# A hybrid attention layer: the inputs also laid out turned by the host, no transposes of them on TensorE

## The chip, the cores and the metric

The kernel runs on 1 core of one Trainium2 chip. The metric is device microseconds (us) of a launch, lower is better. The kernel before took 451.17 us, the median of 3 runs (449.64 to 451.46).

## The reference

One decoder layer for 256 tokens of width 2048 and 256 memory tokens, all in fp32. Two RMS norms at the input are the part that this change touches:

```python
def rmsnorm(x, g):
    y = xf * lax.rsqrt(jnp.mean(xf * xf, axis=-1, keepdims=True) + EPS)
    return (y * g.astype(jnp.float32)).astype(x.dtype)

h = rmsnorm(x, norm_g)                  # 256 x 2048
z = h @ w_in                            # 2048 x 6144
q_a, k_a, v_a, g_a, u_p, g_p, q_m, g_m = jnp.split(z, IN_OFFSETS, axis=-1)
y_a = moba_attention(q_a, k_a, v_a) * jax.nn.silu(g_a)      # here: plain causal, 8 heads x 128
y_p = multiscale_pool(u_p, w_pool, pool_scale) * jax.nn.silu(g_p)
mem_h = rmsnorm(mem, mem_norm_g)        # 256 x 2048
mk, mv = jnp.split(mem_h @ w_mem_kv, 2, axis=-1)            # 2048 x 1024
y_m = memory_attention(q_m, mk, mv) * jax.nn.silu(g_m)      # 4 heads x 128
out = rmsnorm(x + jnp.concatenate([y_a, y_p, y_m], axis=-1) @ w_out, final_norm_g)
```

With 256 tokens and blocks of 256 keys there is one block, so no block is chosen. The factor 1/rms belongs to a token, the gain `g` to a channel.

## The kernel before, in words

All projections are one stream of 144 **pieces**. The weights stand in 18 groups of 512 columns (`MK` and `MV` from w_mem_kv, then `Q0, Q1, K0, K1, V0, V1, GA0, GA1, U, GP, QM, GM` from w_in, then 4 groups of w_out), and each group has 8 pieces of 256 rows (2 tiles `kt` of 128) x 512 columns, 512 KB. Piece n is piece a = n mod 8 of group g = n // 8; MK is n = 0 to 7, MV is 8 to 15, Q0 begins at n = 16.

The products are exact to about fp32: every fp32 operand is split in a high part (rounded to float32r by ScalarE) and a low part (the rest, by VectorE), and TensorE multiplies high by high, high by low, low by high. A piece is 8 pairs of matmuls where the rows of the result are features (`rows_are_features`, L342 and L344), or 12 matmuls of 512 columns where they are tokens (`rows_are_tokens`, L357 to L359).

Each engine has its program written out by hand, in a loop over n; there is no scheduler. The engines are tied by semaphores:

- SP loads piece n into slot n mod 8 of `w_raw`. The first 8 have no wait, later ones wait for `lo_done`, that is until the slot was split.
- ACT (ScalarE) does `split_hi(n + 4)` at step n, after TensorE finished piece n (`piece_used`), since `w_hi` and `w_lo` have 4 slots. DVE (VectorE) does `split_lo(n + 4)` at its step n, after ACT's half.
- TensorE waits before piece n for `lo_done`.

The input side, which the change touches: memory is loaded by rows into `mem_nat` in 8 DMAs of 256 columns, each ahead of the weight piece of the same number. TensorE turns it (`turn_input`, L328, 4 transposes for each 256 channels) into PSUM. ACT and DVE multiply it with the norm's gains, which were turned to columns too (L419, L469), and split it into `memT` (L544, L701), in ACT's program always one step after `split_hi`. So `memT` holds memory without 1/rms. The squares of memory and of x are summed by ACT (L536); `mean_square` on DVE and a power on POOL (GpSimd, L297) make 1/rms. DVE multiplies the values of memory with it at evacuation (L710); for the keys, where tokens stand along the free dimension, TensorE spreads 1/rms over all partitions (`diag` times ones, L473, after piece 9) and POOL multiplies. x is loaded by rows (`x_nat`, L255), multiplied with 1/rms by rows on DVE (L810), and turned in two lots of 16 transposes after pieces 11 and 13.

Of the kernel before, what the change touches and what calls it, by code (L numbers as in the profile page):

```python
# [58 lines left out]
SQUARE_STEPS = {1: (0,), 2: (1,), 3: (2,), 4: (3,), 6: (4, 5), 7: (6,), 8: (7,)}  # L59
# [3 lines left out]
def build(nc, x, mem, norm_g, mem_norm_g, w_in, w_mem_kv, w_pool, pool_scale, w_out, final_g, out):  # L63
    with ExitStack() as ctx:
# [17 lines left out]
        mem_nat = sb("mem_nat", [P, TH, D], F32, early)  # L82
        x_nat = sb("x_nat", [P, TH, D], F32, early)
# [18 lines left out]
        early = ExitStack()  # L102
        probs = sb("probs", [P, NF, 2 * S], F32, early)
# [10 lines left out]
        kept = ExitStack()  # L114
        diag = sb("diag", [P, TH, P], F32, kept)
        mem_rstd = sb("mem_rstd", [P, 1, M], F32, kept)
        kept.close()
# [9 lines left out]
        mem_rows = sb("mem_rows", [KT, P])  # L127
        x_rows = sb("x_rows", [KT + NF, P])
        mem_cols = sb("mem_cols", [P, KT])
        x_cols = sb("x_cols", [P, KT + NF])  # L130
# [19 lines left out]
        mem_rows_landed = sem("mem_rows_landed")  # L150
        x_rows_landed = sem("x_rows_landed")
        wp_landed = sem("wp_landed")
        mem_landed = [sem(f"mem_landed{i}") for i in range(PPG)]
        x_landed = [sem(f"x_landed{i}") for i in range(TH)]
# [10 lines left out]
        rows_turned = sem("rows_turned")  # L165
        cols_ready = sem("cols_ready")
# [74 lines left out]
        def _(sp):  # L241
            for a in range(PPG):

                c = slice(a * MC, (a + 1) * MC)
                sp.dma_start(mem_nat[:, :, c], mem[0, :, c].rearrange("(h p) d -> p h d", p=P)).then_inc(mem_landed[a], 16)
                if a == 0:
                    sp.dma_start(w_raw[:, 0, 0], kv_dram[0, 0, :, 0]).then_inc(first_landed, 16)
                    sp.dma_start(w_raw[:, 0, 1], kv_dram[0, 0, :, 1]).then_inc(landed[0], 16)
                else:
                    sp.dma_start(w_raw[:, a], kv_dram[0, a]).then_inc(landed[a], 16)  # L250
# [5 lines left out]
            sp.dma_start(wp[:, :, :], w_pool[0].rearrange("g c d -> c g d")).then_inc(wp_landed, 16)  # L256
# [21 lines left out]
        def _(pool):  # L278
# [20 lines left out]
            pool.wait_ge(spread_read, 1)  # L299
# [22 lines left out]
        def _(pe):  # L322
            def turn_input(nat, i, kts, bank):

                for kt in kts:
                    for h in range(TH):
                        c = kt % 2 * S + h * P
                        t = pe.transpose(ps[:, bank + kt // 2 % 4, c:c + P], nat[:, h, kt * P:(kt + 1) * P], ident[:, :])  # L328
                    if kt % 2:
                        t.then_inc(turned, 1)  # L330

            def rows_are_features(n, moving):
# [84 lines left out]
            pe.wait_ge(mem_rows_landed, 16)  # L417
            pe.wait_ge(consts_ready, 3)
            pe.transpose(ps[:, 0, 0:KT], mem_rows[:, :], ident[0:KT, 0:KT]).then_inc(rows_turned, 1)  # L419
            for b in range(2):  # L420
                pe.wait_ge(mem_landed[b], 16)
                turn_input(mem_nat, 0, range(2 * b, 2 * b + 2), 4)
                keep_warm(4)

            for n in range(PIECES):
# [10 lines left out]
                if a == 0 and g == Q0:  # L436
                    pe.wait_ge(turned_lo, KT)
                if g == MK:
                    pe.wait_ge(turned_lo, a + 1)
                if g == MK and a == 0:  # L440
                    pe.wait_ge(cols_ready, 1)
                if g == MV and a == 0:
                    pe.wait_ge(turned_lo, PPG)
# [17 lines left out]
                if g == MK and a + 2 < PPG:  # L461
                    pe.wait_ge(mem_landed[a + 2], 16)
                    if a >= 2:
                        pe.wait_ge(turned_lo, a - 1)
                    turn_input(mem_nat, 0, range(2 * a + 4, 2 * a + 6), 4)
                if g == MV and a == 1:
                    pe.wait_ge(turned_lo, PPG)
                    pe.wait_ge(x_rows_landed, 32)
                    pe.transpose(ps[:, 7, M:M + KT + NF], x_rows[:, :], ident[0:KT + NF, 0:KT + NF])  # L469

                    pe.wait_ge(diag_ready, 1)
                    for h in range(TH):
# [35 lines left out]
        def _(act):  # L508
            def split_hi(n):
# [6 lines left out]
                if n == 0:  # L516
                    act.wait_ge(first_landed, 16)
                    act.activation(w_hi[:, 0, 0], w_raw[:, 0, 0], ACT.Copy).then_inc(first_hi, 1)
                    act.wait_ge(landed[0], 16)
                    act.activation(w_hi[:, 0, 1], w_raw[:, 0, 1], ACT.Copy).then_inc(hi_done, 1)  # L520
                    return
# [3 lines left out]
            def square_input(k):  # L525

                if k < 4:
                    i, nat, c, h = 0, mem_nat, k // 2, k % 2
                    for b in range(PPG // 2 * c, PPG // 2 * (c + 1)):
                        act.wait_ge(mem_landed[b], 16)  # L530
                else:
                    i, nat, h, c = 1, x_nat, k // 2 - 2, k % 2
                    act.wait_ge(x_landed[h], 16)
# [348 lines left out]
```

## Time and profile before

| | |
|---|---|
| median of 3 runs | 451.17 us |
| span of the profiled execution | 448.5 us |
| PE busy | 438.1 us (98%) |
| DVE, ACT, POOL busy | 258.7, 217.3, 26.3 us |
| moved by DMA | 85.58 MB, mean 191 GB/s |

The span runs from the first to the last instruction of one execution under the profiler; the runs also hold what lies around it. The page has no separate time for that execution, so 451.17 - 448.5 = 2.67 us stands for what lies around the span. PE is TensorE's matmuls, PEld its weight loads, which run beside them. A matmul's duration in a row overlaps the next one's; the pace of TensorE is the distance from start to start.

### The profile page before, as it was taken

What the parts mean: (1) busy time and instruction counts of PE and PEld (TensorE: products, weight loads), DVE (VectorE), ACT (ScalarE), POOL (GpSimd) and SP (SyncE); (2) the same over time, 40 slices, a digit from 0 to 9 for tenths busy, and PEclk for the clock granted to TensorE, in tenths of its full rate; (3) what the DMA queues carried; (4) which work ended last, traced back from release to release, by engine and by line L of the source; (5) the groups of instructions that cost most, each with busy time, mean ns of one, the idle gap of its engine ahead of it and who ended that gap; (6) DMA issues with size and microseconds to landing.
All of it is one profiled execution on the core that took longest, in us unless ns stands there. A gap on an engine that the chain in (4) does not pass through costs nothing.

```text
span 448.5 us, 6133 instructions
## 1 busy us (share of the span) xinstructions
PE 438.1 (98%) x2324; PEld 375.7 (84%) x2324; DVE 258.7 (58%) x278; ACT 217.3 (48%) x296; POOL 26.3 (6%) x48
## 2 busy tenths in 40 slices
PE   8999999999999999999999999999999999999992
PEld 8888788888888888888888888888888888888882
DVE  3776974545454546736737475947565474648622
ACT  5887643434343433645554544355464544447311
POOL 1002000000000000000011010002000100211200
PEclk9999999999999999999999999999999999999998
DMA  8999455565657576454538966474636356665022
GB/s 257 382 402 369 122 182 187 164 211 159 217 151 215 159 223 193 116 169 137 175 107 270 381 188 193 128 241 148 213 120 190 103 184 224 187 188 187 3 94 94
DMA packets 43857, 85.58 MB, mean 191 GB/s; under 512 B 2708, under 2 KB 5304, under 8 KB 43192
## 3 DMA queue, kind: packets, MB, share of 16 engines
q1 hardware_dynamic: 43328, 82.06, 57.3%
q10 hardware_dynamic: 504, 3.16, 1.8%
q8 instruction: 18, 0.29, 0.3%
q14 instruction: 7, 0.06, 0.0%
HBM read 83.12 MB, written 2.10 MB: 190 GB/s over the span
## 4 chain that ended last, share of the span: by engine, by line
PE 91%; issue 3%; DVE 2%; ACT 1%; DMA 1%; SPq 0%; POOL 0%; POOLq 0%; DVEq 0%; ACTq 0%
PE ps L342 36%; PE ps L344 18%; PE ps L359 10%; PE ps L357 10%; PE ps L358 10%; PE ps L328 2%; DMA mem_nat<-in_mem 1%; ACT squares L536 1%; DVE x_nat L810 1%; PE ps L374 1%; PE ps L403 1%; PE ps L399 1%; PE ps L369 1%; PE ps L389 1%; ACT w_hi L523 0%
## 5 line engine op out<-in xcount | busy, mean ns | idle before, releaser
L690 DVE TENSOR_TENSOR w_lo<-w_raw,w_hi 128x1024 fp32r<-128x1024 f32 x139 | 177.2, 1281 | 136.2 <-ACT w_hi L523 135.5
L342 PE MATMUL ps<-xT,w_hi 128*128 128x512 f32 x640 | 226.7, 399 | 0.0
L523 ACT ACTIVATE w_hi<-w_raw 128x1024 fp32r<-128x1024 f32 x139 | 146.4, 1058 | 154.3 <-PE ps L344 95.9
L344 PE MATMUL ps<-xT,w_lo 128*128 128x256 f32 x640 | 179.2, 280 | 0.0
L342 PEld LDWEIGHTS ps<-xT,w_hi 128*128 128x128 f32 x640 | 120.2, 188 | 29.0
L344 PEld LDWEIGHTS ps<-xT,w_lo 128*128 128x128 f32 x640 | 120.8, 189 | 0.2
L359 PE MATMUL ps<-w_hi,yT 128*128 128x512 f32 x112 | 43.6, 389 | 0.0
L358 PE MATMUL ps<-w_lo,yT 128*128 128x512 f32 x112 | 43.6, 389 | 0.0
L357 PE MATMUL ps<-w_hi,yT 128*128 128x512 f32 x112 | 43.6, 389 | 0.0
L357 PE MATMUL ps<-w_hi,xT 128*128 128x512 f32 x64 | 25.4, 397 | 0.0
L359 PE MATMUL ps<-w_hi,xT 128*128 128x512 f32 x64 | 24.9, 390 | 0.0
L358 PE MATMUL ps<-w_lo,xT 128*128 128x512 f32 x64 | 24.9, 389 | 0.0
L359 PEld LDWEIGHTS ps<-w_hi,yT 128*128 128x128 f32 x112 | 21.0, 188 | 4.4
L358 PEld LDWEIGHTS ps<-w_lo,yT 128*128 128x128 f32 x112 | 21.0, 188 | 4.4
L357 PEld LDWEIGHTS ps<-w_hi,yT 128*128 128x128 f32 x112 | 21.0, 188 | 4.3
L342 PE MATMUL ps<-memT,w_hi 128*128 128x512 f32 x64 | 23.5, 407 | 0.0
L608 ACT ACTIVATE part_b<-ps 128x1024 f32<-128x1024 f32 x11 | 11.3, 1024 | 18.4 <-PE ps L344 18.4
L344 PE MATMUL ps<-memT,w_lo 128*128 128x256 f32 x64 | 18.0, 281 | 0.0
L308 POOL TENSOR_TENSOR gate<-gate,att 128x1024 f32<-128x1024 f32 x4 | 9.6, 2402 | 121.4 <-ACT part_b L649 121.4
L582 ACT ACTIVATE squares<-x_res 128x512 f32<-128x512 f32 x8 | 5.1, 632 | 22.5 <-DVE x_res L849 15.2
L342 PEld LDWEIGHTS ps<-memT,w_hi 128*128 128x128 f32 x64 | 12.0, 188 | 2.9 <-DVE memT L701 0.3
L359 PEld LDWEIGHTS ps<-w_hi,xT 128*128 128x128 f32 x64 | 12.0, 188 | 2.6
(132 smaller groups left out, 373.1 us busy)
## 6 DMA issues: line engine op xcount, KB each, us to landing
w_raw<-in_w_in SPq DMA_DIRECT2D x96, 512.0 KB, 4.0
w_raw<-in_w_out SPq DMA_DIRECT2D x32, 512.0 KB, 4.8
w_raw<-in_w_mem_kv SPq DMA_DIRECT2D x15, 512.0 KB, 11.8
mem_nat<-in_mem SPq DMA_DIRECT2D x8, 256.0 KB, 7.7
x_nat<-in_x SPq DMA_DIRECT2D x2, 1024.0 KB, 14.4
x_res<-in_x ACTq DMA_DIRECT2D x2, 1024.0 KB, 8.7
out<-x_res SPq DMA_DIRECT2D x6, 256.0 KB, 3.0
fg<-in_final_norm_g ACTq DMA_DIRECT2D x1, 1024.0 KB, 13.6
```

What stands on the lines that cost most here:

```text
L308: pool.tensor_tensor(gate[:, :, :], gate[:, :, :], att[:, i % 2], ALU.mult).then_inc(gate_att, 1)
L328: t = pe.transpose(ps[:, bank + kt // 2 % 4, c:c + P], nat[:, h, kt * P:(kt + 1) * P], ident[:, :])
L342: pe.matmul(acc, hi[:, t, f * P:(f + 1) * P], moving[:, kt], start=(kt == 0), stop=(kt == KT - 1), skip_group_check=True)
L344: m = pe.matmul(acc[:, 0:S], lo[:, t, f * P:(f + 1) * P], moving[:, kt, 0], start=False, stop=(kt == KT - 1), skip_group_check=True)
L357: pe.matmul(acc, stationary[:, kt, 0, tok], hi[:, t, :], start=(kt == 0), stop=False)
L358: pe.matmul(acc, stationary[:, kt, 0, tok], lo[:, t, :], start=False, stop=False)
L359: m = pe.matmul(acc, stationary[:, kt, 1, tok], hi[:, t, :], start=False, stop=(kt == KT - 1))
L369: m = pe.matmul(ps[:, b, h * M:(h + 1) * M], qmT[:, f, h * P:(h + 1) * P], mkT[:, f, :], start=True, stop=True)
L523: act.activation(halves_of(n)[0], w_raw[:, n % RAW], ACT.Copy).then_inc(hi_done, 1)
L582: act.activation(squares[:, 0:c.stop - c.start], x_res[:, h, c], ACT.Square, scale=D ** -0.5, accum_out=ssq[:, h, i:i + 1]).then_inc(sq_do ...
L608: act.activation(part_b[:, :, :], ps[:, bank0(g):bank0(g) + NF, S:2 * S], ACT.Copy, scale=FACTOR.get(g, 1.0)).then_inc(part_b_ready, 1)
L690: dve.tensor_tensor(lo, w_raw[:, n % RAW], hi.bitcast(F32), ALU.subtract).then_inc(lo_done, 1)
```

## The change

The host now gives, beside x and memory by rows, both turned: `x_t` and `mem_t`, with 128 channels on the partitions, 16 tiles `kt` and 256 tokens along the free dimension. The three gain vectors come as one block of columns (`columns`, 128 x 36). The weights are laid out by the host so that a piece is one block of 512 KB, in which each partition's two tiles (4 KB) stand together; before, it was two rows of 2 KB.

On the chip the transposes of memory, of x and of the gains go. Memory is split from the turned copy as before, without 1/rms. Memory's rows are loaded at step 20 and squared at steps 24 to 27; 1/rms of memory is spread after piece 50 and then multiplied into keys (POOL) and values (DVE, a new in-place pass). The rows of x are loaded only to be squared (ahead of the weights of pieces 5 and 6, squared at steps 5 to 8); its 1/rms is spread by TensorE after piece 9, and DVE multiplies the turned x in place (`scale_x`, 8 times 128 x 512), one part a step from step 10 on, before the split of that part. The first piece now starts with one tile: ACT's queue loads its first weight half, and TensorE waits for memory tile by tile. The matmuls of the 144 pieces are the same. Of the matmuls on ones ahead of the first piece (L412), the 7 at the start stay and the two lots of 4 go.

The diff, cut:

```diff
-SQUARE_STEPS = {1: (0,), 2: (1,), 3: (2,), 4: (3,), 6: (4, 5), 7: (6,), 8: (7,)}
+SQUARE_STEPS = {5: (0,), 6: (1,), 7: (2,), 8: (3,), 24: (4,), 25: (5,), 26: (6,), 27: (7,)}
+X_FIRST = PPG + 2
@@ SP
-            for a in range(PPG):
-                c = slice(a * MC, (a + 1) * MC)
-                sp.dma_start(mem_nat[:, :, c], mem[0, :, c].rearrange("(h p) d -> p h d", p=P)).then_inc(mem_landed[a], 16)
...
+            sp.dma_start(mem_t_raw[:, 0], mem_t[:, 0]).then_inc(mem_first_landed, 16)
+            sp.dma_start(w_raw[:, 0, 1], kv_dram[0, 0, :, 1]).then_inc(landed[0], 16)
+            sp.dma_start(mem_t_raw[:, 1], mem_t[:, 1]).then_inc(mem_landed[0], 16)
+            for a in range(1, PPG):
+                sp.dma_start(mem_t_raw[:, TPP * a:TPP * (a + 1)], mem_t[:, TPP * a:TPP * (a + 1)]
+                             ).then_inc(mem_landed[a], 16)
+                sp.dma_start(w_raw[:, a], kv_dram[0, a]).then_inc(landed[a], 16)
+                if a in (4, 5):
+                    sp.dma_start(rows[:, a - 4], x_dram[a - 4]).then_inc(rows_landed[a - 4], 16)
             for a in range(PPG):
                 sp.wait_ge(lo_done, a + 1)
                 sp.dma_start(w_raw[:, a], kv_dram[1, a]).then_inc(landed[a], 16)
-                if a in (1, 2):
-                    sp.dma_start(x_nat[:, a - 1], x_dram[a - 1]).then_inc(x_landed[a - 1], 16)
+                sp.dma_start(x_t_raw[:, TPP * a:TPP * (a + 1)], x_t[:, TPP * a:TPP * (a + 1)]
+                             ).then_inc(x_landed[a], 16)
@@ TensorE
+            def spread_rstd(bank):
+                for h in range(TH):
+                    m = pe.matmul(ps[:, bank, h * P:(h + 1) * P], ones[:, :], diag[:, h], start=True, stop=True)
+                m.then_inc(spread, 1)
...
-                if g == MK and a + 2 < PPG:
-                    pe.wait_ge(mem_landed[a + 2], 16)
-                    if a >= 2:
-                        pe.wait_ge(turned_lo, a - 1)
-                    turn_input(mem_nat, 0, range(2 * a + 4, 2 * a + 6), 4)
                 if g == MV and a == 1:
...
                     pe.wait_ge(diag_ready, 1)
+                    spread_rstd(7)
+                if g == V0 and a == 2:
+                    pe.wait_ge(diag_ready, 2)
+                    spread_rstd(3)
@@ ScalarE
+            def mem_to_hi(kts):
+                for kt in kts:
+                    if kt == 0:
+                        act.wait_ge(mem_first_landed, 16)
+                    elif kt == 1 or kt % TPP == 0:
+                        act.wait_ge(mem_landed[kt // TPP], 16)
+                    act.activation(memT[:, kt, 0], mem_t_raw[:, kt], ACT.Copy,
+                                   scale=cols[:, MEM_GAIN + kt:MEM_GAIN + kt + 1]).then_inc(mem_hi, 1)
...
                 if g == MK and a + 2 < PPG:
-                    turned_to_hi(memT, 0, a + 2, 4)
+                    mem_to_hi((2 * a + 4, 2 * a + 5))
@@ VectorE
+            def scale_x(b):
+                dve.wait_ge(x_landed[b], 16)
+                own = x_t_raw[:, 2 * b:2 * b + 2]
+                dve.tensor_tensor(own, own, x_rstd[:, :, :].to_broadcast([P, 2, S]), ALU.mult).then_inc(scaled, 1)
...
+                if n == X_FIRST:
+                    dve.wait_ge(spread, 1)
+                    dve.tensor_copy(x_rstd[:, 0, :], ps[:, 7, 0:S]).then_inc(spread_read, 1)
+                    dve.wait_ge(spread_read, 1)
+                if X_FIRST <= n < X_FIRST + PPG:
+                    scale_x(n - X_FIRST)
                 if n == 0:
                     split_lo(3)
                 for m in pieces_to_split(n):
                     split_lo(m)
-                if g == MK and a == 5:
-                    mean_square(0)
-                if g == MK and a == 6:
-                    dve.wait_ge(rstd_ready, 1)
...
+                if X_FIRST <= n < X_FIRST + PPG:
+                    x_to_lo(n - X_FIRST)
+                if n == X_FIRST - 1:
+                    mean_square(0)
+                    spread_diag(0)
@@ host
+    def turned(a):
+        return a[0].T.reshape(KT, P, S).transpose(1, 0, 2)
+    def pieces(w):
+        return w[0].reshape(PPG, TPP, P, -1, COLS).transpose(3, 0, 2, 1, 4)
```

The order in which the instructions stand changes at three places.

SP's queue at the start of the program, before: memory and weights take turns, the rows of x (`x_nat`) come behind the weights of pieces 8 and 9.

```order
L245 DMA mem_nat<-in_mem 128x2x256
L250 DMA w_raw<-in_w_mem_kv 128x2x512
L253 DMA w_raw<-in_w_mem_kv 128x2x512 [waits lo_done] x2
L255 DMA x_nat<-in_x 128x2048
L253 DMA w_raw<-in_w_mem_kv 128x2x512 [waits lo_done]
L255 DMA x_nat<-in_x 128x2048
L253 DMA w_raw<-in_w_mem_kv 128x2x512 [waits lo_done] x5
```

The same queue after, from the weights of piece 4 (the second row) on; `rows` are the rows of x.

```order
L246 DMA mem_t_raw<-in_mem_t 128x512
L248 DMA w_raw<-in_w_mem_kv 128x1024
L250 DMA rows<-in_x 128x2048
L246 DMA mem_t_raw<-in_mem_t 128x512
L248 DMA w_raw<-in_w_mem_kv 128x1024
L250 DMA rows<-in_x 128x2048
L246 DMA mem_t_raw<-in_mem_t 128x512
L248 DMA w_raw<-in_w_mem_kv 128x1024
L246 DMA mem_t_raw<-in_mem_t 128x512
L248 DMA w_raw<-in_w_mem_kv 128x1024
L253 DMA w_raw<-in_w_mem_kv 128x1024 [waits lo_done]
```

The rows of x moved ahead of the weights of pieces 5, 6 and 7.

DVE around the norm's sum before: `ms_in` (L694, L695) stands after the split of piece 9 and `diag` after that of piece 10; the three splits in the last row are those of pieces 11 to 13.

```order
L690 TENSOR_TENSOR w_lo<-w_raw,w_hi 128x1024 [waits hi_done]
L694 TENSOR_REDUCE ms_in<-ssq_in 128x2 [waits squared]
L695 TENSOR_SCALAR ms_in<-ms_in 128x2 [waits dve_self]
L690 TENSOR_TENSOR w_lo<-w_raw,w_hi 128x1024 [waits hi_done]
L799 TENSOR_SCALAR diag<-ident,rstd_in 128x128 [waits rstd_ready]
L799 TENSOR_SCALAR diag<-ident,rstd_in 128x128
L723 SCALAR_TENSOR_TENSOR mkT<-ps,part_b 128x1024 [waits part_b_ready,piece_used]
L690 TENSOR_TENSOR w_lo<-w_raw,w_hi 128x1024 [waits hi_done] x3
```

The same place after; the three splits in the second row are again those of pieces 11 to 13.

```order
L722 SCALAR_TENSOR_TENSOR mkT<-ps,part_b 128x1024 [waits part_b_ready,piece_used]
L663 TENSOR_TENSOR w_lo<-w_raw,w_hi 128x1024 [waits hi_done] x3
L667 TENSOR_REDUCE ms_in<-ssq_in 128x2 [waits squared]
L668 TENSOR_SCALAR ms_in<-ms_in 128x2 [waits dve_self]
L704 TENSOR_SCALAR diag<-ident,rstd_in 128x128 [waits rstd_ready]
L704 TENSOR_SCALAR diag<-ident,rstd_in 128x128
L794 COPY x_rstd<-ps 128x256 [waits spread]
L691 TENSOR_TENSOR x_t_raw<-x_t_raw,x_rstd 128x512 [waits x_landed0,spread_read]
```

The norm's sum and `diag` moved behind the split of piece 13. On PE the matmuls on `diag` (L473, now L326) stay where they were, after piece 9.

ACT's program after, from the split of piece 5 on: the pair of memory tiles of piece 4 stands behind it, that of piece 5 behind the split of piece 6. It was so before too, with `turned_to_hi` in the place of `mem_to_hi`.

```order
L490 ACTIVATE w_hi<-w_raw 128x1024 [waits landed5,piece_used]
L515 ACTIVATE memT<-mem_t_raw,cols 128x256 [waits mem_landed4]
L515 ACTIVATE memT<-mem_t_raw,cols 128x256
L490 ACTIVATE w_hi<-w_raw 128x1024 [waits landed6,piece_used]
L515 ACTIVATE memT<-mem_t_raw,cols 128x256 [waits mem_landed5]
L515 ACTIVATE memT<-mem_t_raw,cols 128x256
L490 ACTIVATE w_hi<-w_raw 128x1024 [waits landed7,piece_used]
```

What moved here is only what the pair is made from.

## Rows read from the trace of the kernel before

**Rows 1.** Stretches: length; busy by engine; PEclk, DMA share, GB/s.

```profile
61.06:441.50 380.44, 379.34 (x2001) 325.12 (x1999) 213.49 (x208) 173.83 (x223) 19.98 (x14) 1.00 0.56 174
```

**Rows 2.** PE in order of time: start, duration; Q0 begins in the last row.

```profile
8.12 0.47 PE L342 MATMUL ps<-memT,w_hi 128*128 128x512 f32 x1
...
30.85 0.40 PE L342 MATMUL ps<-memT,w_hi 128*128 128x512 f32 x1
...
33.68 0.40 PE L357 MATMUL ps<-w_hi,memT 128*128 128x512 f32 x1
...
45.20 0.39 PE L359 MATMUL ps<-w_hi,memT 128*128 128x512 f32 x1
46.55 1.94 PE L328 MATMUL ps<-ident,x_nat 128*128 128x128 f32 x16 [0.97 <-DVE x_nat L810]
48.25 0.48 PE L357 MATMUL ps<-w_hi,memT 128*128 128x512 f32 x1
...
61.06 0.39 PE L342 MATMUL ps<-xT,w_hi 128*128 128x512 f32 x1
```

**Rows 3.** ACT in order of time: the splits of pieces 4, 5 and 7.

```profile
15.01 1.06 ACT L523 ACTIVATE w_hi<-w_raw 128x1024 fp32r<-128x1024 f32 x1 [1.12 <-DMA w_raw<-in_w_mem_kv]
15.98 0.82 ACT L544 ACTIVATE memT<-ps,mem_cols 128x256 fp32r<-128x256 f32 x2
17.12 1.06 ACT L523 ACTIVATE w_hi<-w_raw 128x1024 fp32r<-128x1024 f32 x1 [0.32 <-DMA w_raw<-in_w_mem_kv]
...
22.84 1.06 ACT L523 ACTIVATE w_hi<-w_raw 128x1024 fp32r<-128x1024 f32 x1 [0.18 <-DMA w_raw<-in_w_mem_kv]
```

**Rows 4.** DVE and PE in order of time, around the start of piece 3.

```profile
17.25 0.87 DVE L701 SCALAR_TENSOR_TENSOR memT<-ps,mem_cols,memT 128x256 fp32r<-128x256 f32 x2
...
18.17 0.50 PE L342 MATMUL ps<-memT,w_hi 128*128 128x512 f32 x1
```

**Rows 5.** The rows of x: first issue on SP, and from issue to landing.

```profile
14.69 0.98 SPq L255 DMA_DIRECT2D x_nat<-in_x  x1
...
DMA to landing us min/median/max: 13.3/14.4/15.6
```

**Rows 6.** Three stretches, columns as in rows 1.

```profile
12.00:22.00 10.00, 9.96 (x61) 8.62 (x61) 8.31 (x11) 8.30 (x15) 0.00 (x0) 1.00 1.07 382
22.00:28.00 6.00, 6.00 (x40) 5.33 (x38) 4.30 (x7) 5.58 (x10) 0.00 (x0) 1.00 1.04 413
30.00:44.00 14.00, 14.00 (x69) 11.54 (x68) 9.67 (x15) 10.16 (x15) 2.57 (x3) 1.00 1.05 374
```

**Rows 7.** PE in order of time: the spreading of 1/rms after piece 9.

```profile
38.92 0.39 PE L359 MATMUL ps<-w_hi,memT 128*128 128x512 f32 x1
39.24 0.23 PE L469 MATMUL ps<-ident,x_rows 20*128 20x20 f32 x1
39.40 0.71 PE L473 MATMUL ps<-diag,ones 128*128 128x128 f32 x4
39.87 0.48 PE L357 MATMUL ps<-w_hi,memT 128*128 128x512 f32 x1
```

**Rows 8.** DVE in order of time: `diag`; split of piece 13, then the norm.

```profile
33.28 0.48 DVE L799 TENSOR_SCALAR diag<-ident,rstd_in 128x128 f32<-128x128 f32 x2
...
40.56 1.23 DVE L690 TENSOR_TENSOR w_lo<-w_raw,w_hi 128x1024 fp32r<-128x1024 f32 x1 [0.76 <-ACT w_hi L523]
41.70 0.15 DVE L694 TENSOR_REDUCE ms_in<-ssq_in 128x2 f32<-128x4 f32 x1
...
42.87 3.54 DVE L810 TENSOR_SCALAR x_nat<-x_nat,rstd_in 128x1024 f32<-128x1024 f32 x2 [0.41 <-POOL rstd_in L297]
```

**Rows 9.** PE's first matmuls, its last one, and a stretch behind it.

```profile
1.00 3.36 PE L412 MATMUL ps<-ones 128*128 128x128 f32 x14 [1.00 <-POOL ones L279]
...
5.37 1.05 PE L412 MATMUL ps<-ones 128*128 128x128 f32 x8
...
440.01 0.39 PE L359 MATMUL ps<-w_hi,yT 128*128 128x512 f32 x1
...
445.00:446.00 1.00, 0.00 (x0) 0.00 (x0) 0.00 (x0) 0.00 (x0) 0.00 (x0) 0.81 1.10 326
```

More of the change, by code:

```diff
@@ L102, in build @@
         early = ExitStack()
+        rows = sb("rows", [P, TH, D], F32, early)
+        early.close()
+        early = ExitStack()
         probs = sb("probs", [P, NF, 2 * S], F32, early)
@@ L126, in build @@
         ones = sb("ones", [P, P])
[L127 to L130, printed above, removed]
+        diag = sb("diag", [P, TH, P])
+        x_rstd = sb("x_rstd", [P, 1, S])
+        mem_rstd = sb("mem_rstd", [P, 1, M])
+        cols = sb("cols", [P, 2 * KT + NF])
         wp = sb("wp", [P, NF, P])
@@ L515, in split_hi, with split_first_hi @@
                     act.wait_ge(piece_used, n - 2 * SPLIT + 1)
-                if n == 0:
+                act.wait_ge(landed[n % RAW], 16 * (n // RAW + 1))
+                act.activation(halves_of(n)[0], w_raw[:, n % RAW], ACT.Copy).then_inc(hi_done, 1)
+            def split_first_hi(t):
+                if t == 0:
                     act.wait_ge(first_landed, 16)
                     act.activation(w_hi[:, 0, 0], w_raw[:, 0, 0], ACT.Copy).then_inc(first_hi, 1)
+                else:
                     act.wait_ge(landed[0], 16)
@@ L520, in split_hi @@
                     act.activation(w_hi[:, 0, 1], w_raw[:, 0, 1], ACT.Copy).then_inc(hi_done, 1)
-                    return
-                act.wait_ge(landed[n % RAW], 16 * (n // RAW + 1))
-                act.activation(halves_of(n)[0], w_raw[:, n % RAW], ACT.Copy).then_inc(hi_done, 1)
[L525 to L533, printed above, removed]
-                if k:
-                    act.wait_ge(squared, k)
-                act.activation(squares[:, 0:D // 2], nat[:, h, c * D // 2:(c + 1) * D // 2], ACT.Square,
-                               accum_out=ssq_in[:, i, h, c:c + 1]).then_inc(squared, 1)
@@ new lines, in x_to_lo, with spread_diag @@
+            def x_to_lo(b):
+                dve.wait_ge(x_hi, b + 1)
+                for kt in (2 * b, 2 * b + 1):
+                    m = dve.scalar_tensor_tensor(out=xT[:, kt, 1], in0=x_t_raw[:, kt],
+                                                 scalar=cols[:, X_GAIN + kt:X_GAIN + kt + 1],
+                                                 in1=xT[:, kt, 0].bitcast(F32), op0=ALU.mult, op1=ALU.subtract)
+                m.then_inc(x_lo, 1)
+            def spread_diag(i):
+                dve.wait_ge(rstd_ready, i + 1)
+                for h in range(TH):
+                    m = dve.tensor_scalar(diag[:, h], ident[:, :], rstd_in[:, i, h:h + 1], None, ALU.mult)
+                m.then_inc(diag_ready, 1)
@@ L775, in _ @@
             dve.wait_ge(table_loaded, 1)
-            dve.wait_ge(rows_turned, 1)
-            dve.tensor_copy(mem_cols[:, :], ps[:, 0, 0:KT]).then_inc(cols_ready, 1)
-            for b in range(2):
-                turned_to_lo(memT, 0, b, 4)
-                split_lo(b)
+            dve.wait_ge(consts_ready, 3)
+            dve.wait_ge(cols_landed, 16)
+            mem_to_lo((0,))
+            split_first_lo(0)
+            mem_to_lo((1,))
+            split_first_lo(1)
+            mem_to_lo((2, 3))
+            split_lo(1)
             split_lo(2)
```

214 lines of the change are left out of this document (97 added, 117 removed).

## The prediction, made before the changed kernel ran

> **What bounds the kernel now.** I read the stretches first, to see which engine is full and where. From 61.06 us, where group Q0 begins, to the last matmul TensorE is busy 379.34 of 380.44 us, at a granted clock of 1.00 (2.4 GHz), while DVE and ACT are busy 213 and 174 us [rows 1]. The change alters nothing that TensorE does there but one pair of small matmuls. So the question is when Q0 starts. Whatever moves that start moves the end by as much.
>
> TensorE in order of time up to Q0 [rows 2] shows where 61.06 us come from. MK starts at 8.12 and takes 33.68 - 8.12 = 25.56 us. Its piece 7, with nothing between its matmuls, takes 33.68 - 30.85 = 2.83 us; 8 of them are 22.64, and the other 2.92 us are the six lots of transposes of memory. MV takes 27.38 us. A piece of it is 12 matmuls; from 33.68 to 38.92 lie 23 distances, 0.228 us each [rows 2, 7], so a piece is 2.73 and eight are 21.8. The rest is the spreading (0.63 us, from 39.24 to 39.87 [rows 7]) and two lots of 16 transposes of x; the first, with its wait for DVE, spans 45.20 + 0.23 to 48.25 = 2.8 us.
>
> So some 7.5 us in front of Q0, and up to 2.5 us of an earlier start, look free to take. Two other views say they are not. ACT in order of time [rows 3] shows that it waited for weights before the splits of pieces 4, 5 and 7. The split of piece 4 began at 15.01 the moment its weights were there, then ACT split the memory tiles of piece 3 (15.98, 0.82 us), DVE took their low part (17.25, 0.87 us), and TensorE began piece 3 at 18.17, 0.05 us later [rows 4]. MK thus already ran on the heels of the transfers: piece 3 could start 18.17 - 15.01 = 3.16 us after the weights of piece 4 had landed. The same order on ACT ties piece 4 to the weights of piece 5, and piece 5 to those of piece 6. The DMA share is 1.04 to 1.07 from 12 to 28 us [rows 6]: the transfer engines are full.
>
> **The transfers of MK.** I count megabytes up to and with a piece's weights in SP's queue: memory 0.262 each, weights 0.524 each, half of x's rows 1.05. Piece 4: 5 x 0.786 = 3.93 before, and 3.93 after. Piece 5: 4.72 before, 5.77 after, as the first half of x stands ahead. Piece 6: 5.50 before, 7.60 after. Piece 7: 6.29 and 8.39. When would 7.60 MB have landed before? 4.72 MB were there at 17.1 (the split of piece 5 [rows 3]). The first half of x's rows, 8.39 MB deep in the queue, was issued at 14.69 and took at least 13.3 us: 28.0 [rows 5]. Between them 3.67 MB in 10.9 us, 0.337 MB per us (piece 7's weights, 6.29 MB at 22.84, came 1.1 us behind this line). 7.60 MB give 17.1 + 2.88 / 0.337 = 25.65 us. Piece 5 could start 3.16 us later, at 28.8.
>
> Against this stands that rows in DRAM get longer: weights 4 KB instead of 2, memory 2 KB instead of 1, x's rows stay 8 KB. The stretch 22 to 28 us, in which x's 8 KB rows moved among others, reached 413 GB/s, that of 30 to 44 us with weights alone 374 [rows 6]: 10% more. Not all of it will reach the piece that is waited for, since a DMA is there only with the slowest of its engines. Bounds: nothing, or 15%. I take 8%, near the measured 10%: from about 1 us, the first issue, (25.65 - 1) / 1.08 + 1 = 23.8 us for the weights of piece 6.
>
> A rule speaks against this. The Trainium skill (DMA: Bandwidth & Descriptors, Specifications) puts the smallest transfer that reaches line rate at 512 B, so that rows of 2 KB would already be at full rate and 4 KB bring nothing. By the rule the sum is the lower bound of the gain, 454.2 us; rows 6, 413 against 374 GB/s, don't agree with it.
>
> So piece 5 starts at 23.8 + 3.16 = 27.0, three pieces of 2.83 follow, and MK ends at 35.45 instead of 33.68. The earlier start of piece 0 is absorbed in waits ahead of pieces 1, 3, 4 and 5: 3.93 MB stand ahead of piece 3 as before. Saving the six lots of transposes (2.92 us) only makes TensorE wait longer.
>
> **The norm of x.** On DVE the sum of squares and `diag` now stand behind the split of piece 13. That split needs ACT's split of piece 13, which waits until TensorE has finished piece 9. TensorE wants `diag` right after piece 9. So it stands still for a whole chain that starts with its own last matmul: end of that matmul 0.39 [rows 7], ACT's split 1.06 [rows 3], DVE's split until the reduction starts 1.14, reduction until DVE's first operation with 1/rms 1.17 (POOL's power lies in it), `diag` 0.48 [rows 8], handing over 0.05 [rows 4]. Sum 4.29 us; without a wait the next matmul comes 0.32 us after the last one's start [rows 7]. A stall of 4.0 us. Nothing else runs on TensorE then, and queued behind it are pieces 10 and on. Before, `diag` was ready 5.6 us early (33.28 + 0.48 against 39.40 [rows 7, 8]). Nothing is early enough to soften the stall, since the chain begins at TensorE itself, however late MK ends.
>
> MV then is 21.8 + spreading 0.47 (39.40 to 39.87 [rows 7]) + 4.0 = 26.3 us, where it was 27.38: the transposes of x and their wait go, and the stall takes nearly all of it. Q0 starts at 35.45 + 26.3 = 61.75.
>
> **The rest.** DVE gets scale_x, 8 times 128 x 512. I price it as half of the 128 x 1024 subtraction, 0.62 us (bounds: 0.4 and the full 1.23). A step from 10 to 17 is then 1.23 + 0.87 + 0.62 = 2.7 us beside a piece of 2.73; a split is wanted only three pieces after its step begins, so the lag that gathers, with MV's evacuation 1 to 2 us, costs nothing. At the upper bound 8 x 0.6 = 5 us of lag would just eat those three pieces. The low part of x's part b is due at piece 16 + b and made at step 10 + b: six pieces of cover. ACT's pairs keep their 0.82 us. Squares of memory at steps 24 to 27 and its two extra DMAs of 1.05 MB run at a DMA share near 0.56 [rows 1]: hidden. The second spreading, after piece 50, adds 0.47 us on TensorE. Its `diag` is made at step 31, long before. The keys' and values' multiplications run on POOL and DVE three pieces ahead of the first waiter: nothing.
>
> **Sum.** Q0 0.69 us later, plus 0.47: 1.16 us. Profiled span 448.5 + 1.2 = 449.7; with the 2.67 us around it, 452.3 us against the median of 451.17.
>
> **The rivals.**
>
> *No gain from longer rows.* Weights of piece 6 at 25.65, piece 5 at 28.8, MK ends at 37.3, Q0 at 63.6: 2.54 + 0.47 = 3.0 us, 454.2. For it: piece 7's weights came behind my line. Against: 413 GB/s.
>
> *The gap lowers TensorE's clock.* Its first 14 matmuls took 3.36 us, 240 ns each, later ones of the same shape 1.05 us for 8, 131 ns [rows 9]: the engine began at about half pace and had the full one by 5.37, some 4.4 us after its start. If the stall sent it back, it would lose some 2 us again, with pieces 10 and 11 at the lower of the two levels (1.2 GHz): 454.3 us. It decides once the granted clock falls inside the gap. Against it: after the last matmul's end at 440.40 the clock was still 1.00 until 445; 0.81 between 445 and 446 puts the fall near 445.6, 5.2 us on [rows 9], and the gap is about 3.9. The Trainium skill (TensorE: Matmul & The Clock Gate, Why this matters for your kernels) warns of idle gaps between bursts of matmuls because the clock then drops back to half. By that rule alone, 454.3.
>
> *The transfers don't bind.* With piece 0 at about 5.7 (an estimate: 8.12 less the two lots of matmuls on ones and the transposes) and no waits in MK, Q0 starts at 5.7 + 22.6 + 26.3 = 54.6, and the time is 445.2. Piece 5 at 19.8 would need 7.60 MB landed by 16.7, 484 GB/s from 1 us on, and no row shows more than 413. Being faster by 0.5% needs them by 20.4, 392 GB/s landed, where before it was near 0.31 MB per us. It could only be so if the transfers of x did not hold up those behind them.
>
> **Chances.** Forecast 0.5 (own range 451.0 to 453.5: gain of 15% to 3% from the rows), lower clock 0.2, no gain 0.2, transfers don't bind 0.08, and 0.02 for a lag of DVE that costs. 0.5% is 2.26 us, about what a measurement of this kernel tells from no change: faster is below 448.9, slower above 453.4. Faster takes the fourth case, 0.08. Slower takes nearly all of the second and most of the third, with a little of the first: 0.36. Same 0.56. The range, 449.9 to 455.9, takes in both slower cases with 1.6 us for their sizes, and leaves the fast one out.
>
> **What would show it.** No L328 rows; TensorE idle in front of pieces 3 to 5, put down to DVE's `memT`, with ACT waiting for `w_raw` there; the weights of piece 6 split near 24. One gap of about 4 us after piece 9 that ends with `diag`, with split, reduction, power and `diag` in a row behind ACT. Granted clock 1.00 behind it. Q0 near 61.7, and 379 to 380 us from there to the last matmul. I would be wrong if MK's pieces followed each other without gaps, if `diag` came before piece 9 ended, or if DVE held up pieces 14 to 19.

## The result and the profile after

The changed kernel takes 453.53 us, the median of 4 runs (452.95 to 454.34), against 450.65 for the kernel before on the same chip (4 runs, 449.64 to 451.46). The measured ratio is 1.0079, 95% interval 1.0062 to 1.0097; the quotient of the two medians is 1.0064. It is slower, by under 1%. The profiled execution took 454.34 us, of which 452.2 are its span: 3.7 us more than the span before.

PE in order of time up to Q0, to be laid beside [rows 2, 4, 7]; in brackets the idle time before a row and what ended it:

```profile
7.02 0.77 PE L340 MATMUL ps<-memT,w_hi 128*128 128x512 f32 x1 [2.66 <-DVE w_lo L673]
...
7.80 0.63 PE L340 MATMUL ps<-memT,w_hi 128*128 128x512 f32 x1
...
8.44 0.63 PE L340 MATMUL ps<-memT,w_hi 128*128 128x512 f32 x1
...
12.92 0.40 PE L340 MATMUL ps<-memT,w_hi 128*128 128x512 f32 x1
...
13.28 0.40 PE L340 MATMUL ps<-memT,w_hi 128*128 128x512 f32 x1
...
22.09 0.50 PE L340 MATMUL ps<-memT,w_hi 128*128 128x512 f32 x1 [1.03 <-DVE memT L683]
...
26.55 0.50 PE L340 MATMUL ps<-memT,w_hi 128*128 128x512 f32 x1 [1.41 <-DVE memT L683]
...
35.13 0.40 PE L355 MATMUL ps<-w_hi,memT 128*128 128x512 f32 x1
...
40.37 0.39 PE L357 MATMUL ps<-w_hi,memT 128*128 128x512 f32 x1
44.75 1.23 PE L326 MATMUL ps<-diag,ones 128*128 128x128 f32 x4 [3.98 <-DVE diag L704]
45.62 0.77 PE L355 MATMUL ps<-w_hi,memT 128*128 128x512 f32 x1
46.20 0.63 PE L356 MATMUL ps<-w_lo,memT 128*128 128x512 f32 x1
46.62 0.63 PE L357 MATMUL ps<-w_hi,memT 128*128 128x512 f32 x1
...
64.34 0.39 PE L340 MATMUL ps<-xT,w_hi 128*128 128x512 f32 x1
```

The reader sees three things: TensorE waits in front of pieces 4 (22.09) and 5 (26.55) for the split of memory; it stands still for 3.98 us behind piece 9; and behind that gap its matmuls follow each other at 0.43 us, not 0.23. Q0 starts at 64.34 instead of 61.06. A fourth is easy to miss: TensorE stood idle for 2.66 us before its first piece, and until 12.9 a pair of matmuls takes 0.64 us there (7.80 to 8.44), not 0.36 (12.92 to 13.28). That delays no later piece: the wait of 1.03 us in front of piece 4 is left even so.

ACT in order of time, the splits of the weights of pieces 4, 5 and 6, beside [rows 3]:

```profile
14.49 1.06 ACT L490 ACTIVATE w_hi<-w_raw 128x1024 fp32r<-128x1024 f32 x1 [0.95 <-DMA w_raw<-in_w_mem_kv]
15.46 0.89 ACT L515 ACTIVATE memT<-mem_t_raw,cols 128x256 fp32r<-128x256 f32 x2
18.93 1.06 ACT L490 ACTIVATE w_hi<-w_raw 128x1024 fp32r<-128x1024 f32 x1 [2.58 <-DMA w_raw<-in_w_mem_kv]
...
23.38 1.06 ACT L490 ACTIVATE w_hi<-w_raw 128x1024 fp32r<-128x1024 f32 x1 [2.59 <-DMA w_raw<-in_w_mem_kv]
```

The weights of pieces 5 and 6 are 4.4 us apart, where 2.1 lay between those of 4 and 5 before: the rows of x stand between them. Each of TensorE's two waits ends 3.2 us after such a split.

The chain that ended last, behind piece 9 (start, duration, what), beside [rows 8]:

```profile
40.80 1.06 ACT w_hi L490
41.89 1.22 DVE w_lo L663
43.47 0.72 POOL rstd_in L297
44.21 0.49 DVE diag L704 x2
44.75 1.23 PE ps L326 x4
```

ACT's split begins at the end of piece 9, and everything follows one by one up to TensorE.

Stretches (length, busy by engine, then PEclk, DMA share, GB/s), beside [rows 1, 9]:

```profile
43.00:44.00 1.00, 0.00 (x0) 0.00 (x0) 0.35 (x3) 0.00 (x0) 0.53 (x1) 0.82 1.05 418
44.00:45.00 1.00, 0.25 (x1) 0.26 (x2) 0.48 (x2) 0.00 (x0) 0.17 (x1) 0.50 1.00 397
...
50.00:51.00 1.00, 1.00 (x5) 0.78 (x4) 0.00 (x0) 0.10 (x1) 0.00 (x0) 0.76 0.00 0
...
64.34:443.75 379.41, 379.41 (x2004) 325.59 (x2003) 220.51 (x223) 180.31 (x236) 23.20 (x16) 1.00 0.54 180
446.00:447.00 1.00, 0.00 (x0) 0.00 (x0) 0.52 (x2) 0.46 (x1) 0.45 (x1) 0.71 0.00 0
```

A granted clock of 0.82 in a stretch of 1 us is 0.64 us at 1.00 and the rest at 0.50: it fell to the lower level (1.2 GHz) at 43.6, inside the gap, and came back near 50.5 (0.76 in the stretch from 50). From Q0 to the start of the last matmul TensorE is busy all the time, as before.

### The profile page after: what moved, and what is told of

Same layout as the page of the kernel before. It is cut to its first block, busy times and chain, and to the rows that moved or that the text cites. A ratio compares the mean times of both kernels' runs of the same rounds, so it can differ in the third digit from the quotient of the medians.

```text
span 452.2 us, 5982 instructions
## 1 busy us (share of the span) xinstructions
PE 434.1 (96%) x2246; PEld 370.9 (82%) x2246; DVE 261.6 (58%) x284; ACT 219.0 (48%) x296; POOL 26.5 (6%) x48
## 4 chain that ended last, share of the span: by engine, by line
PE 89%; DMA 3%; issue 3%; SPq 2%; DVE 1%; ACT 1%; POOL 0%; POOLq 0%; DVEq 0%; ACTq 0%
PE ps L340 34%; PE ps L342 17%; PE ps L355 11%; PE ps L356 11%; PE ps L357 11%; DMA w_raw<-in_w_mem_kv 3%; PE ps L372 1%; PE ps L403 1%; PE ps L399 1%; PE ps L367 1%; SPq L246 1%; PE ps L387 1%; SPq L248 1%; DVE w_lo L663 1%; ACT w_hi L490 0%
## 5 line engine op out<-in xcount | busy, mean ns | idle before, releaser
L357 PE MATMUL ps<-w_hi,yT 128*128 128x512 f32 x112 | 43.6, 389 | 0.0
L356 PE MATMUL ps<-w_lo,yT 128*128 128x512 f32 x112 | 43.6, 389 | 0.0
L355 PE MATMUL ps<-w_hi,yT 128*128 128x512 f32 x112 | 43.6, 389 | 0.0
L340 PE MATMUL ps<-memT,w_hi 128*128 128x512 f32 x64 | 25.4, 434 | 5.1 <-DVE w_lo L673 2.7
L340 PEld LDWEIGHTS ps<-memT,w_hi 128*128 128x128 f32 x64 | 13.4, 209 | 9.2 <-DVE memT L683 6.0
L342 PE MATMUL ps<-memT,w_lo 128*128 128x256 f32 x64 | 19.1, 298 | 0.0
## 6 DMA issues: line engine op xcount, KB each, us to landing
rows<-in_x SPq DMA_DIRECT2D x2, 1024.0 KB, 11.7
```

The source lines that it names most:

```text
L340: pe.matmul(acc, hi[:, t, f * P:(f + 1) * P], moving[:, kt], start=(kt == 0), stop=(kt == KT - 1), skip_group_check=True)
L342: m = pe.matmul(acc[:, 0:S], lo[:, t, f * P:(f + 1) * P], moving[:, kt, 0], start=False, stop=(kt == KT - 1), skip_group_check=True)
L355: pe.matmul(acc, stationary[:, kt, 0, tok], hi[:, t, :], start=(kt == 0), stop=False)
L356: pe.matmul(acc, stationary[:, kt, 0, tok], lo[:, t, :], start=False, stop=False)
L357: m = pe.matmul(acc, stationary[:, kt, 1, tok], hi[:, t, :], start=False, stop=(kt == KT - 1))
```

## The experiments

Ratios are to the kernel before, run on the same chip, with 95% intervals (its medians beside the experiments were 449.72 to 450.02 us). MK end and Q0 are the starts of MV's and Q0's first matmul in each kernel's profile; the last but one column counts, behind piece 9, how long TensorE worked at the clock's low level (all times in us).

| run | us | ratio | MK end | gap behind the norm | at the low level | Q0 |
|---|---|---|---|---|---|---|
| before | 450.65 | 1 | 33.68 | 0 | 0 | 61.06 |
| after | 453.53 | 1.0079 (1.0062 to 1.0097) | 35.13 | 3.98 | 5.7 | 64.34 |
| fill | 451.57 | 1.0036 (1.0024 to 1.0048) | 34.89 | filled, then 0.86 | 0 | 61.40 |
| late_spread | 447.70 | 0.9955 (0.9941 to 0.9970) | 34.83 | 0 | 0 | 57.08 |
| spread_one | 448.88 | 0.9981 (0.9971 to 0.9991) | 35.22 | 1.27 | 0 | 59.04 |
| rows_late | 451.96 | 1.0049 (1.0031 to 1.0068) | 33.55 | 4.0 | 3.4 | 61.64 |
| mem_first | 451.50 | 1.0034 (1.0016 to 1.0052) | 32.80 | 3.98 | 3.4 | 60.89 |
| kv_rows | 454.23 | 1.0099 (1.0059 to 1.0138) | 35.47 | 4.0 | 5.9 | 64.70 |
| rows_old | 453.90 | 1.0086 (1.0069 to 1.0103) | 36.59 | 3.99 | 5.9 | 65.86 |
| stall_before | 455.96 | 1.0137 (1.0119 to 1.0154) | 33.51 | 3.95 | 6.0 | 66.52 |
| both | 446.44 | 0.9918 (0.9891 to 0.9946) | 33.24 | 0 | 0 | 55.47 |
| both_mem | 444.15 | 0.9865 (0.9838 to 0.9892) | 31.12 | 0 | 0 | 53.47 |
| both_mem_warm | 443.44 | 0.9857 (0.9834 to 0.9879) | 30.83 | 0 | 0 | 53.51 |
| best | 444.52 | 0.9881 (0.9858 to 0.9903) | 32.55 | 0 | 0 | 54.84 |

**fill.** Does the clock cost by itself? 14 matmuls on ones, which nobody reads, go into the gap (the view counts them as x28).

```diff
                 if g == MV and a == 1:
+                    for i in range(14):
+                        pe.matmul(ps[:, 7, S:S + P], ones[:, :], ones[:, :], start=True, stop=True)
                     pe.wait_ge(diag_ready, 1)
```

> The changed kernel with 14 idle matmuls on ones in the gap after piece 9, into PSUM columns nobody reads; every wait stays. Theory (the fall of TensorE's clock costs by itself): the wait for diag stays, some 4.0 us from the end of piece 9 to the spreading, but the granted clock stays 1.00 and pieces 10 and 11 run at 0.23 us a matmul instead of 0.43; Q0 some 2.7 us earlier, time 450.8. Rival (pieces 10 and 11 are slow since their splits or the transfers are late): still slow, 453.5.

PE in order of time:

```profile
40.34 3.29 PE L453 MATMUL ps<-ones 128*128 128x128 f32 x28
44.49 0.71 PE L326 MATMUL ps<-diag,ones 128*128 128x128 f32 x4 [0.86 <-DVE diag L706]
44.95 0.47 PE L355 MATMUL ps<-w_hi,memT 128*128 128x512 f32 x1
45.27 0.39 PE L356 MATMUL ps<-w_lo,memT 128*128 128x512 f32 x1
```

and the stretch in which the clock had fallen after:

```profile
44.00:45.00 1.00, 0.51 (x5) 0.52 (x5) 0.43 (x2) 0.00 (x0) 0.00 (x0) 1.00 1.03 414
```

The diag comes as late as it did, but the clock stays at 1.00 and pieces 10 and 11 run at full pace. Q0 is 2.94 us earlier, 0.24 of it through MK. So the clock cost 2.7 us of that execution; by the ratios it is 0.4%, 1.9 us; a low level that did not last as long in every execution would make that difference. This is not shown, since only one execution of a kernel has a trace; that of after was the longest of its four (a span of 452.2 us, the others 450.8 to 451.9). The rival falls: nothing else makes those pieces slow.

**late_spread** and **spread_one.** Is the gap a matter of place alone?

```diff
-X_FIRST = PPG + 2
+X_FIRST = PPG + 4        # spread_one: PPG + 3
-                if g == MV and a == 1:      # TensorE: wait for diag, spread
+                if g == MV and a == 3:      # spread_one: a == 2
-                if n == X_FIRST - 1:        # DVE: mean_square(0), spread_diag(0)
+                if n == PPG + 1:
```

> The changed kernel with the spreading of 1/rms on TensorE moved from after piece 9 to after piece 11, and the work on x two steps later; the sum of squares and diag stay at step 9. Theory: no stall (4.0 us) and so no fall of the clock (2.7 us): 446.8. Rival (the work on x is then too late for Q0 and the wait only moves in front of pieces 16 to 23): a new wait for x's low part of 2 us or more, 449 or above.

> The changed kernel with the spreading after piece 10 instead of 9 (late_spread had 11). Theory: one piece of 2.7 us covers most of the chain, a wait of 1.3 us stays, and the gap is then too short for the clock to fall: 453.5 - 2.7 - 2.7 = 448.1, 0.4 to 1.3 above late_spread. Rival (any wait there lets the clock fall): 450.5 or more.

late_spread: no wait behind the norm and none in front of Q0, which starts at 57.08, 7.26 us earlier, where 4.0 + 2.7 and 0.3 through MK were to be had. 447.7 us against the forecast 446.8. spread_one: one piece in between leaves 1.27 us of the gap (1.3 forecast), and the clock stays up:

```profile
PE ps L326 <- DVE diag L704: 1.3, 1, 1.3
```

(the waits of PE: us in total, times, longest). 448.9 us where 448.1 was forecast.

**stall_before.** The same place in the kernel before, with nothing else of the change.

```diff
-                if g == MK and a == 5:
-                    mean_square(0)
-                if g == MK and a == 6:
-                    dve.wait_ge(rstd_ready, 1)
-                    ...                      # diag
                 if g == MV and a == 1:
+                    mean_square(0)
+                    dve.wait_ge(rstd_ready, 1)
+                    ...                      # diag
                     mean_square(1)
```

> The kernel before, with nothing changed but the place of memory's sum of squares and diag on DVE: behind the split of piece 13 instead of behind those of pieces 9 and 10, where the changed kernel has the norm of x. Theory (the stall is made by that place alone): TensorE waits 4.0 us for diag after piece 9, and its clock may fall as it did after: 4.0 plus up to 2.7 us less what the wait for x after piece 11 (1 us) takes over, 453 to 457 against 449.7. Rival (the stall needs the changed kernel's other work): within 1 us of 449.7.

PE's waits, then the stretch in which the clock fell:

```profile
PE ps L473 <- DVE diag L798: 3.9, 1, 3.9
```

```profile
42.00:43.00 1.00, 0.00 (x0) 0.00 (x0) 0.29 (x2) 0.00 (x0) 0.68 (x1) 0.68 1.05 387
```

455.96 us, 1.4% above the kernel before. Moving four instructions of DVE behind the split of piece 13 makes gap and slow clock in the old kernel too. Q0 starts 5.46 us later than before: the gap of 3.95 and the slow clock (at most 3.0, half of 6.0), less the wait of 0.97 us for x in front of the transposes [rows 2], which the stall takes over.

**rows_late** and **mem_first.** What holds MK up? One moves the rows of x in SP's queue behind the weights of piece 7, the other leaves them and takes memory's tiles out from behind the next piece's weights.

```diff
 # rows_late, SP
-                if a in (4, 5):
-                    sp.dma_start(rows[:, a - 4], x_dram[a - 4]).then_inc(rows_landed[a - 4], 16)
+            for h in range(TH):
+                sp.dma_start(rows[:, h], x_dram[h]).then_inc(rows_landed[h], 16)
 # mem_first, ACT; the same on DVE
             split_hi(1)
+            mem_to_hi((4, 5))
             split_hi(2)
...
-                if g == MK and a + 2 < PPG:
-                    mem_to_hi((2 * a + 4, 2 * a + 5))
+                if g == MK and a + 3 < PPG:
+                    mem_to_hi((2 * a + 6, 2 * a + 7))
```

> The changed kernel with the rows of x issued behind the weights of piece 7 instead of behind those of pieces 4 and 5; nothing else. Theory (2.1 MB in front of the weights of pieces 5 and 6 hold up MK): pieces 4 and 5 without waits, MK ends near 31.9 instead of 35.13, stall and slow clock behind piece 9 stay, time 450.3. Rival (the transfers hold MK up whatever their order, through the total of bytes): the waits come back in front of later pieces, 452.5 to 453.5.

> The changed kernel with memory's tiles of a piece split one step earlier on ACT and DVE, so that they stand behind the split of the weights of the same piece and no longer behind those of the next. SP's queue stays, with the rows of x where they are. Theory (TensorE waits in MK only since the tiles stand behind the next piece's weights): pieces 4 and 5 start without a wait, MK ends near 32 instead of 35.13; stall and slow clock stay; 450.4. Rival (the bytes themselves are late): MK ends no earlier than 34.5, 453.

rows_late, ACT in order of time:

```profile
21.50 1.06 ACT L490 ACTIVATE w_hi<-w_raw 128x1024 fp32r<-128x1024 f32 x1 [0.97 <-PE ps L342]
27.44 1.06 ACT L490 ACTIVATE w_hi<-w_raw 128x1024 fp32r<-128x1024 f32 x1 [4.09 <-DMA w_raw<-in_w_mem_kv]
```

and PE:

```profile
30.61 0.50 PE L340 MATMUL ps<-memT,w_hi 128*128 128x512 f32 x1 [0.67 <-DVE memT L683]
```

The waits ahead of pieces 4 and 5 are gone, as the theory has it. But the weights of piece 8 now stand behind the rows of x, ACT waits 4.09 us for them, and piece 7's memory tiles stand behind that split: a new wait at 30.61. MK ends 1.6 us earlier, not 3.2. Part of what the rival says came true, by the same tie as before, one place further.

mem_first, PE:

```profile
27.05 0.50 PE L340 MATMUL ps<-memT,w_hi 128*128 128x512 f32 x1 [1.54 <-DVE memT L684]
...
32.80 0.40 PE L355 MATMUL ps<-w_hi,memT 128*128 128x512 f32 x1
```

With the queue as it was, one order on ACT and DVE brings MK's end from 35.13 to 32.80; one wait is left, for piece 6, whose own weights land at 23.9. So the tie to the next piece's weights was worth 2.3 us of MK's end; the wait that is left, 1.54 us, ends 3.16 us after the split of piece 6's own weights and is put down to the bytes themselves. (mem_first's low clock at its start, from 8.3 to 11.7, moves nothing here, since piece 6 is held anyway.) Times: 451.96 and 451.50 us where 450.3 and 450.4 were forecast; gap and clock stayed in both.

**kv_rows** and **rows_old.** Did longer rows make the transfers faster?

```diff
 # both: weights of MK and MV in two rows of 2 KB a partition
-        "w_mem_kv": pieces(inputs["w_mem_kv"]),
+        "w_mem_kv": inputs["w_mem_kv"],
 # rows_old also: turned memory tile by tile, rows of 1 KB
-        "mem_t": turned(inputs["mem"]),
+        "mem_t": inputs["mem"][0].T.reshape(KT, P, S),
```

> The changed kernel with the weights of MK and MV in the old layout, two rows of 2 KB for each partition; all else stays. Theory (longer rows brought the transfers some 10%): the weights of piece 6 split near 25.0 to 25.5 instead of 23.38, MK ends 1.5 to 2 us later, about 455.3. Rival (rows of 2 KB are already at full rate): 23.4 and 453.5.

> The changed kernel with both kinds of short rows back in MK's loads: weights of MK and MV in rows of 2 KB (alone, in kv_rows, it put the split of piece 6 at 23.72 instead of 23.38) and turned memory in rows of 1 KB (tile by tile in DRAM). Theory (memory's short rows, not the weights', made the transfers of before slow): the weights of piece 6 split at 25 or later, MK ends 1.5 us or more later, 455. Rival (row length counts for little in this queue, and my line through the landings of before was too low for another reason): below 24.3, 454.5.

The split of piece 6's weights on ACT, first kv_rows, then rows_old:

```profile
23.72 1.06 ACT L491 ACTIVATE w_hi<-w_raw 128x1024 fp32r<-128x1024 f32 x1 [2.69 <-DMA w_raw<-in_w_mem_kv]
```

```profile
24.84 1.06 ACT L491 ACTIVATE w_hi<-w_raw 128x1024 fp32r<-128x1024 f32 x1 [2.85 <-DMA w_raw<-in_w_mem_kv]
```

and the stretch from 2 to 12 us, first before, then after, then rows_old:

```profile
2.00:12.00 10.00, 9.68 (x60) 8.81 (x59) 4.38 (x9) 5.65 (x11) 0.76 (x21) 1.00 0.99 317
```

```profile
2.00:12.00 10.00, 7.34 (x27) 6.36 (x26) 4.50 (x8) 6.43 (x12) 0.77 (x21) 1.00 1.00 357
```

```profile
2.00:12.00 10.00, 6.43 (x27) 5.60 (x26) 4.12 (x7) 6.04 (x11) 0.76 (x21) 0.83 1.00 320
```

With memory in rows of 1 KB instead of 2 the split comes 1.12 us later (24.84 against 23.72), with weights in rows of 2 KB instead of 4 0.34 us later (23.72 against 23.38). The second is no more than the spread of profiles: in the four kernels that have the queue and the layout of after (after, fill, late_spread, spread_one) that split begins between 23.14 and 23.47. At full DMA share 320 GB/s move with the short rows and 357 with the long. What row length brings here lies in the short rows of memory, 1 KB; I had looked for it in the weights, and kv_rows missed its forecast by over 1 us in MK's end. rows_old also lays memory's tiles elsewhere in DRAM, and nothing tells that from the length of the rows. In the time the two runs can't be told from after (the intervals overlap); the statement rests on the landings, one profile each.

**both, both_mem, both_mem_warm, best.** The parts put together: late_spread and rows_late; with mem_first; with `keep_warm(12)` for `keep_warm(7)`; with the gain columns ahead of the first weight half on ACT's queue.

> late_spread and rows_late together. Theory: the two add, 6.7 + 3.2 us: 443.6. Rival (with MK faster, the rows of x come too late to be squared by step 9, or DVE gets behind): 446 or above.

> late_spread, rows_late and mem_first together. In the run with the first two, piece 7 still waited 1.3 us, as its memory tiles stood behind the split of piece 8, whose weights landed at 27.1 behind the rows of x. Theory: with the tiles a step earlier that wait goes, MK ends 1.5 us earlier than the 33.24 of that run, 445.0. Rival (ACT or DVE has too much to do in MK): no better than 446.4.

> The same with 12 instead of 7 idle matmuls on ones before the first piece, so that TensorE is busy until the first tile is there. Theory (the first piece or two run at the clock's lower level since TensorE had stood idle from 4.4 to 7.0): the first pieces at full pace, up to 2 us if MK is not held by transfers, 443.5 to 445. Rival (MK's start is held by the transfers of the first weights anyway): as both_mem, within 0.5 us.

> both_mem_warm with the gain columns issued first on ACT's queue and the first weight half behind them, since ACT's first operation waited until 5.1 for the columns. Theory: TensorE starts 0.3 to 0.4 us earlier and all behind it follows, 443.1. Rival (the weight half then lands later by as much, or piece 1 waits for its weights anyway): 443.4, no change.

both took 446.4, not 443.6: rows_late had given only half of its forecast, and the wait for piece 7 was there (1.3 us). That is the rival's time but not its cause: TensorE waited neither for the norm nor in front of Q0. mem_first took the wait for piece 7 away: 444.2, with no wait of TensorE between its first matmul and Q0. More idle matmuls at the start left Q0 where it was (53.51 against 53.47). They did keep the clock up: in both_mem it is low from 8.1 to 11.5, in both_mem_warm not at all. But there TensorE waits 0.92 us for the weights of piece 1 (until 10.98) instead, so that MK ends only 0.3 us earlier. 443.4 against 444.2 is within the intervals, so I count them as nothing. The order of the two DMAs was no gain, in spite of the name: in best's profile piece 0 starts at 6.30 instead of 7.04, but TensorE waits 1.88 us in front of piece 1 (until 11.20), and from 12.5 to 15.9 its clock is at the low level:

```profile
11.20 0.47 PE L340 MATMUL ps<-memT,w_hi 128*128 128x512 f32 x1 [1.88 <-DVE w_lo L664]
```

```profile
13.00:15.00 2.00, 2.00 (x7) 1.71 (x7) 1.95 (x4) 1.05 (x2) 0.00 (x0) 0.50 1.03 399
```

both_mem_warm beats before by 1.4% and after by 2.2% (0.9857 / 1.0079), with all that the change brought in:

```profile
53.51 0.39 PE L340 MATMUL ps<-xT,w_hi 128*128 128x512 f32 x1
```

## Why the prediction was right or wrong

The forecast was 452.3 us within 449.9 to 455.9; measured 453.5. The time is in the range, but the likeliest case, no change by 0.5%, is not what came. It is the forecast's sum plus the rival that I had given 0.2. That the time came within 1.2 us is partly luck: the sum said 1.2 us more than before, and it was 2.9 by the medians of the two kernels on the same chip and 3.7 by the spans. The base of the sum, 451.17, stood 0.5 above the median of before there; and the 2.67 us taken for what lies around the span were 2.1 in each of the four runs of after (454.34 - 452.2 in the profiled one).

*The end of MK.* 35.45 forecast, 35.13 measured; the weights of piece 6 at 23.8 and 23.38, the hold of 3.16 us between that split and piece 5 measured as 26.55 - 23.38 = 3.17. mem_first and rows_late show that both named causes, the rows of x in the queue and the tie on ACT, are real. The two factors of the landing were each a little off in opposite directions: without longer rows it would have been 24.84 (rows_old), not 25.65, so the line through the landings of before was 0.8 us too late; and longer rows brought (24.84 - 1) / (23.38 - 1), 6.5%, not 8%, and mostly through memory's rows, not the weights'. The start was read wrong without a price: piece 0 began at 7.02, as ACT waited for the columns until 5.12, not at the 5.7 that the last rival assumed, and ran at half pace. Both vanish in the waits in front of pieces 4 and 5; the one forecast in front of piece 3 did not come. By the 512 B of the Trainium skill (DMA: Bandwidth & Descriptors, Specifications) row length would have brought nothing; that agrees with the weights (0.34 us, no more than the spread) and not with memory (1.12).

*The stall.* 4.0 us forecast, 3.98 measured, link by link. late_spread and stall_before show it from both sides.

*The rest.* scale_x took 0.69 us instead of 0.62, DVE kept pace, and TensorE waited for nothing from 44.75 on. From Q0's start to the last matmul's end lie 379.80 us (64.34 to 443.75 + 0.39) against 379.34 before (61.06 to 440.40): 0.46 for the second spreading, 0.47 forecast. With the 3.28 us at Q0 that makes the 3.7 of the span.

*The clock: the step that failed.* "Against it: after the last matmul's end at 440.40 the clock was still 1.00 until 445 ... the fall near 445.6, 5.2 us on, and the gap is about 3.9." That took one delay for the least one. The fall came 2.9 us after TensorE's last matmul in the profile of after (end 40.76, fall 43.6), 3.1 in stall_before (39.3 to 42.4, the small transpose of the gains last) and in rows_old (42.2 to 45.3); and behind the last matmul of after, which ended at 444.14, it came at 446.4, 2.3 us on (0.71 from 446 to 447 is 0.42 us at 1.00). The row of before was the longest of them all. The Trainium skill (TensorE: Matmul & The Clock Gate, Why this matters for your kernels) warned of such gaps, and the trace of after agrees, with 0.50 from 44 to 45. The price was set too low as well: 2.0 us, against 2.7 (from Q0, fill) to 2.9 (half of 5.7) in the profiled execution, since the low level lasted 5.7 us of TensorE's work there and not the 4.4 of the start; in rows_late and mem_first it lasted 3.4. With the rival's price added, the sum is 452.3 + 2.0 = 454.3 by the prediction, 453.5 measured as a median.

*Transfers that don't bind* was excluded rightly: no kernel here had MK's end before 30.8.

## What to carry to other kernels

Where one engine is full, follow a moved instruction along its whole program: DVE's norm was moved behind a split that waits for TensorE's latest piece, and TensorE then waits for the norm, so nothing hides the chain as long as its reader stands there. Moving the consumer two pieces back costs nothing and was worth 1.2% here. And a load that nobody waits for soon (the rows for the squares) still holds up all that is queued behind it, and each thing that stands behind a wait for those in an engine's program.

## What the runs showed of the hardware

When TensorE stopped, the granted clock fell to 0.50 between 2.1 us (spread_one, behind its last matmul) and 5.2 us (before) after the matmul that ended last, in profiles of kernels that hardly differ. The fall can come after the work has begun again: in rows_late TensorE stood from 39.16 to 43.14 and the clock fell at 43.8; in best it stood for 1.88 us, and the fall came 1.3 us after the gap. Each of the six gaps of 4 us behind piece 9 was followed by the low level, while waits of 1.3 to 1.6 us (spread_one behind piece 9; after, mem_first and rows_old in MK) left the clock at 1.00, and with idle matmuls in the gap it stayed up. Behind piece 9 the low level lasted 3.4 us (rows_late, mem_first) or 6.8 us (after, kv_rows, rows_old, stall_before), and TensorE worked 3.4 to 6.0 of them; in best and at the start of fill, spread_one, mem_first, rows_old, both and both_mem it lasted 3.4. The gap of 4 us is therefore to be priced at its own length plus 1.7 to 3 us, half of that work.

The column of the granted clock is not to be trusted alone at a program's start: in after it shows 1.00 from 2 to 14 us, while the pairs of matmuls took 0.64 us from 7.0 to 12.9.

With the gap the executions of a kernel also lie further apart: the spans of rows_late go from 448.7 to 451.7 us, those of spread_one, with no fall behind piece 9, from 446.5 to 447.0 (10 runs each). A low level of 3.4 us in some executions and 6.8 in others would make that; it is not shown, since only one of each has a trace.
